# Closing norm of the stored rows interleaved with the last item's gate and result steps

### What does this kernel compute?

```python
def rmsnorm(x, g):
    y = x * lax.rsqrt(jnp.mean(x * x, axis=-1, keepdims=True) + EPS)
    return y * g
...
z2 = rmsnorm(h, norm2_g) * (1.0 + sc2) + sh2
h = h + g2 * moe(z2, ...)        # per expert: act(xb @ w_gu + b_gu) @ w_down + b_down, times the gate
return rmsnorm(h, final_g)
```

### Which lines change?

ScalarE now takes square and root of three row tiles ahead of the last item's sigmoids, takes the squares of tiles 3 to 7 between the sigmoids, and the five roots in one instruction behind the last sigmoid. VectorE scales three tiles ahead of the activations of the last item, and the other five between the unit results: one behind that of unit 3, two behind that of unit 2, two behind that of unit 1. The row of `final_g`, 512 KB when broadcast, is loaded into `gacc`, which is free by then, as soon as the item table is ready (near 440 us); before, it was loaded into a weight buffer near 1960 us. All loops and computations ahead of the last item are as they were.

```diff
-        final_g = big[:, SLOT_OF_PAIR[0], 0:D]
+        final_g = gacc.rearrange("p a n -> p (a n)")
+        ROWS_AHEAD = 3
...
             sp_.wait_ge(items_ready, 1)
+            sp_.dma_start(final_g, ins["final_g"].rearrange("(a n) -> a n", a=1).broadcast_to([P, D])
+                          ).then_inc(fing_in, SEMW)
...
-            sp_.wait_ge(freed[0], total)
-            sp_.dma_start(final_g, ins["final_g"].rearrange("(a n) -> a n", a=1).broadcast_to([P, D])
-                          ).then_inc(fing_in, SEMW)
...
-            units_down(act, units, sigmoid)
+            def square_row(t):
+                act.wait_ge(xr_in[t], 2 * SEMW)
+                if t:
+                    act.wait_ge(fin_sum, t)
+                act.activation(squared, h_rows[:, t, :], ACT.Square, accum_out=ssum[:, t:t + 1]).then_inc(fin_sum, 1)
+            def root_rows(t0, t1):
+                act.wait_ge(fin_sum, t1)
+                act.activation(srt[:, t0:t1], ssum[:, t0:t1], ACT.Sqrt, bias=eps[:, 0:1], scale=1.0 / D).then_inc(fin_root, 1)
             act.wait_ge(out_idx_made, 1)
-            for t in range(TT):
-                act.wait_ge(xr_in[t], 2 * SEMW)
-                act.activation(squared, h_rows[:, t, :], ACT.Square, accum_out=ssum[:, t:t + 1]).then_inc(fin_sum, 1)
-                act.wait_ge(fin_sum, t + 1)
-                act.activation(srt[:, t:t + 1], ssum[:, t:t + 1], ACT.Sqrt, bias=eps[:, 0:1], scale=1.0 / D
-                               ).then_inc(fin_root, 1)
+            act.wait_ge(z_made[1], total)
+            act.sem_inc(may_start, 1)
+            for t in range(ROWS_AHEAD):
+                square_row(t)
+                root_rows(t, t + 1)
+            by_units(act, units, 3, lambda: sigmoid(3))
+            for t in (3, 4):
+                square_row(t)
+            by_units(act, units, 2, lambda: sigmoid(2))
+            for t in (5, 6):
+                square_row(t)
+            by_units(act, units, 1, lambda: sigmoid(1))
+            square_row(7)
+            sigmoid(0)
+            root_rows(ROWS_AHEAD, TT)
...
-            activate_all(units, place, bias_at)
...
-            dve.wait_ge(fing_in, SEMW)
-            for t in range(TT):
-                dve.wait_ge(fin_root, t + 1)
-                dve.reciprocal(rstd[:, t:t + 1], srt[:, t:t + 1]).then_inc(fin_rstd, 1)
-                dve.wait_ge(fin_rstd, t + 1)
-                dve.scalar_tensor_tensor(out=h_rows[:, t, :], in0=h_rows[:, t, :], scalar=rstd[:, t:t + 1],
-                                         in1=final_g, op0=ALU.mult, op1=ALU.mult).then_inc(fin_made, 1)
-                if t in (1, 4, 7):
-                    by_units(dve, units, 3 - t // 3, lambda u=3 - t // 3: result_last(u))
-            result_last(0)
...
+            dve.wait_ge(fing_in, SEMW)
+            for t in range(ROWS_AHEAD):
+                dve.wait_ge(fin_root, t + 1)
+                dve.reciprocal(rstd[:, t:t + 1], srt[:, t:t + 1]).then_inc(fin_rstd, 1)
+                dve.wait_ge(fin_rstd, t + 1)
+                scale_row(t)
+            activate_all(units, place, bias_at)
...
+            by_units(dve, units, 3, lambda: result_last(3))
+            dve.wait_ge(fin_root, ROWS_AHEAD + 1)
+            dve.reciprocal(rstd[:, ROWS_AHEAD:TT], srt[:, ROWS_AHEAD:TT]).then_inc(fin_rstd, 1)
+            dve.wait_ge(fin_rstd, ROWS_AHEAD + 1)
+            scale_row(3)
+            by_units(dve, units, 2, lambda: result_last(2))
+            scale_row(4)
+            scale_row(5)
+            by_units(dve, units, 1, lambda: result_last(1))
+            scale_row(6)
+            scale_row(7)
             dve.wait_ge(finq_in, SEMW * 4)
             dve.sem_inc(may_start, 1)
-            units_down(dve, units, rescale)
+            result_last(0)
+            by_units(dve, units, 3, lambda: rescale(3))
+            by_units(dve, units, 2, lambda: rescale(2))
+            by_units(dve, units, 1, lambda: rescale(1))
+            rescale(0)
```

More of the change, by code:

```diff
@@ L2180, in _, with scale_row @@
             last_step(dve.tensor_copy(gate_cur, gate_of[:, bass.ds(last_item * UMAX, UMAX)]))
-            activate_all(units, place, bias_at)
+            dve.sem_inc(may_start, 1)
+            rescaled = counter(dve, "rescaled")
+            def scale_row(t):
+                dve.scalar_tensor_tensor(out=h_rows[:, t, :], in0=h_rows[:, t, :], scalar=rstd[:, t:t + 1],
+                                         in1=final_g, op0=ALU.mult, op1=ALU.mult).then_inc(fin_made, 1)
             def result_last(u):
@@ L2187, in result_last @@
                 dve.tensor_tensor(y_sb[:, u, :], y_sb[:, u, :], acc_q[:, u, :], ALU.add).then_inc(y_summed, 1)
-            dve.wait_ge(acc_out, prior * SEMW + SEMW * TT)
-            dve.wait_ge(accq_in, gathered * SEMW)
-            dve.wait_ge(fing_in, SEMW)
-            for t in range(TT):
-                dve.wait_ge(fin_root, t + 1)
-                dve.reciprocal(rstd[:, t:t + 1], srt[:, t:t + 1]).then_inc(fin_rstd, 1)
-                dve.wait_ge(fin_rstd, t + 1)
-                dve.scalar_tensor_tensor(out=h_rows[:, t, :], in0=h_rows[:, t, :], scalar=rstd[:, t:t + 1],
-                                         in1=final_g, op0=ALU.mult, op1=ALU.mult).then_inc(fin_made, 1)
-                if t in (1, 4, 7):
-                    by_units(dve, units, 3 - t // 3, lambda u=3 - t // 3: result_last(u))
-            result_last(0)
-            rescaled = counter(dve, "rescaled")
             def rescale(u):
@@ L2211, in rescale @@
                                          in1=final_q, op0=ALU.mult, op1=ALU.mult).then_inc(fixed_made, 1)
+            dve.wait_ge(fing_in, SEMW)
[5 more added lines that the diff above has]
+            activate_all(units, place, bias_at)
+            dve.wait_ge(acc_out, prior * SEMW + SEMW * TT)
+            dve.sem_inc(may_start, 1)
+            dve.wait_ge(accq_in, gathered * SEMW)
+            dve.sem_inc(may_start, 1)
+            by_units(dve, units, 3, lambda: result_last(3))
[9 more added lines that the diff above has]
+            scale_row(7)
             dve.wait_ge(finq_in, SEMW * 4)
             dve.sem_inc(may_start, 1)
-            units_down(dve, units, rescale)
+            result_last(0)
[3 more added lines that the diff above has]
+            rescale(0)
 _INS = ['x', 'c', 'ada_w', 'ada_b', 'norm1_g', 'w_in', 'conv_w', 'conv_b', 'lru_wr', 'lru_br', 'lru_wi', 'lru_bi',
```

### What does the profiler show before the change?

How to read it: one execution, slowest core, us unless ns; L and a number is a source line. 1 busy time by engine, 2 the same in 40 slices (tenths; PEclk the granted TensorE clock), 3 DMA queues, 4 the chain that set the end, 5 groups by cost and what they waited for, 6 DMA issues and landing times.

```text
span 2006.7 us, 54461 instructions
## 1 busy us (share of the span) xinstructions
PE 1923.5 (96%) x20484; PEld 803.7 (40%) x20485; DVE 991.3 (49%) x2309; ACT 359.2 (18%) x742; POOL 461.6 (23%) x498
## 2 busy tenths in 40 slices
PE   6999999969899899999999999999999999999996
PEld 4444445423333334343444343334433444334432
DVE  3577565255443445444545445544555444444435
ACT  4253122221101111111111111111111111111003
POOL 1200041033222222222231222222222222222221
PEclk9999999989999999999999999999999999999998
DMA  9433336141952945959495978979798797999995
GB/s 352 150 120 126 126 114 201 76 177 42 367 190 59 368 155 201 367 181 372 153 373 199 388 254 337 349 278 400 282 369 316 280 404 282 389 403 349 326 329 197
DMA packets 120672, 521.86 MB, mean 260 GB/s; under 512 B 14592, under 2 KB 40848, under 8 KB 71472
## 3 DMA queue, kind: packets, MB, share of 16 engines
q1 hardware_dynamic: 89264, 470.45, 60.0%
q0 software_dynamic: 31168, 50.78, 11.1%
q10 hardware_dynamic: 192, 0.06, 0.0%
HBM read 488.85 MB, written 32.78 MB: 260 GB/s over the span
## 4 chain that ended last, share of the span: by engine, by line
PE 89%; DMA 8%; DVE 2%; issue 1%; ACT 0%; DVEq 0%; ACTq 0%; POOL 0%; SPq 0%; POOLq 0%
PE psum L1410 45%; PE psum L1430 23%; PE psum L1121 6%; PE psum L1317 5%; DMA big<-in_exp_w_down_dram 4%; DMA big<-in_exp_w_gu_dram 3%; PE psum L1252 3%; PE psum L1173 2%; PE psum L1187 1%; PE psum L1361 1%; PE psum L1137 0%; PE psum L1373 0%; DMA big<-in_w_out_dram 0%; PE psum L1146 0%; PE psum L1245 0%
## 5 line engine op out<-in xcount | busy, mean ns | idle before, releaser
L1410 PE MATMUL psum<-big,r 128*32 128x512 f32 x9152 | 998.0, 594 | 16.4 <-DMA big<-in_exp_w_gu_dram 9.3
L1410 PEld LDWEIGHTS psum<-big,r 128*32 128x32 f32 x9152 | 291.7, 110 | 676.0 <-issue 654.0
L1430 PE MATMUL psum<-big,r 128*32 128x256 f32 x9152 | 509.2, 382 | 15.4 <-DVE r L2092 12.9
L767 POOL DMA_INDIRECT acc_rows<-r,scatter_idx x139 | 221.6, 1594 | 682.2 <-DVE r L2102 622.2
L1430 PEld LDWEIGHTS psum<-big,r 128*32 128x32 f32 x9152 | 293.2, 111 | 210.7 <-DVE r L2092 13.2
L998 ACT ACTIVATE r<-r,shift 128x128 f32<-128x128 f32 x368 | 150.9, 481 | 846.3 <-PE psum L1410 805.0
L2099 DVE TENSOR_TENSOR r<-psum,r 128x256 f32<-128x256 f32 x143 | 60.6, 424 | 266.7 <-PE psum L1430 265.7
L2077 DVE TENSOR_TENSOR r<-psum,r 128x256 f32<-128x256 f32 x143 | 60.4, 422 | 257.0 <-PE psum L1410 223.8
L2050 DVE STREAM_TRANSPOSE r<-r 128x1024 f32<-128x1024 f32 x46 | 95.9, 2086 | 170.7 <-issue 170.7
L756 POOL DMA_INDIRECT r<-hs_rows,gather_idx x143 | 142.8, 998 | 123.6 <-issue 123.6
L1008 ACT ACTIVATE r<-r 128x256 f32<-128x256 f32 x143 | 59.6, 416 | 477.1 <-DVE r L2083 477.1
(11 more groups left out here) (321 smaller groups left out, 1003.3 us busy)
## 6 DMA issues: line engine op xcount, KB each, us to landing
big<-in_exp_w_gu_dram SPq DMA_DIRECT2D x256, 1024.0 KB, 13.2
big<-in_exp_w_down_dram SPq DMA_DIRECT2D x128, 1024.0 KB, 16.7
big<-in_ada_w_dram SPq DMA_DIRECT2D x8, 2048.0 KB, 12.9
r<-bias_pack SPq DMA_DIRECT2D x128, 96.0 KB, 13.2
r<-in_x_dram SPq DMA_DIRECT2D x16, 512.0 KB, 9.4
big<-in_ada_w_dram SPq DMA_DIRECT2D x8, 1024.0 KB, 12.6
big<-in_w_in_dram SPq DMA_DIRECT2D x4, 2048.0 KB, 15.3
big<-in_w_out_dram SPq DMA_DIRECT2D x2, 2048.0 KB, 12.6
```

The lines of the kernel that those rows point to most:

```text
L767: pool.indirect_dma_start(acc_quarters, bass.IndirectOffsetOnAxis(ap=scatter_idx[:, u:u + 1], axis=0), y_sb[:, u, :], None, bounds_check=4 ...
L1410: last = pe.matmul(psum[32 * j:32 * j + 32, u, :].rearrange("p (a n) -> p a n", a=2), izT[:, k, u * UNIT:(u + 1) * UNIT], rhs[:, :, 256 * ...
L1430: ins_ = pe.matmul(psum[32 * i:32 * i + 32, DOWN_BANK[u], 0:256], actT[:, u, f, :], down_slab(f)[:, 256 * i:256 * i + 256], start=(f == 0) ...
```

### What were the times without the change?

| what | value |
|---|---|
| median of 3 timed runs | 2022.74 us |
| the profiled execution, its own time / its span | 2008.42 / 2006.7 us |
| TensorE busy | 1923.5 us (96%) |
| VectorE busy | 991.3 us (49%) |
| ScalarE busy | 359.2 us (18%) |
| one sum of squares of a row tile on ScalarE (L1047), with the read of the accumulator | 1.04 + 0.19 us |
| one root of a row tile on ScalarE (L1049) | 0.29 us |
| one reciprocal on VectorE (L2194) | 0.16 us |
| last write to the output by GpSimd (L826) begins | 1998.80 us |

### What happened to the run time?

Run time stayed within half a per cent, up by 0.21%.

The changed kernel takes 2027.93 us (median of 19 runs, 2025.57 to 2029.15). The kernel before, timed beside it, takes 2023.07 us (19 runs, 2020.80 to 2026.41). The ratio is 1.0021, with a 95% interval of 1.0015 to 1.0028. The change makes the kernel slower, by 0.2%: the medians lie 4.9 us apart, and the ratio, which lies a little under the quotient of the medians, puts it at 4.2 us (3.0 to 5.7). The prediction was 2020.6 us (2017.4 to 2023.0), faster.

What follows compares the result with a forecast made beforehand. TensorE was taken to set the pace for nearly the whole span, VectorE the stretch up to the last result. Activations 3.6 us later, then results and five scalings, end it 2.4 us earlier: 2020.6 us, range 2017.4 to 2023.0.

Steps and rivals of the forecast that it cites:

- VectorE bounds the end, from the last activation to the last result: Last item, 1975.15 to 1992.73: VectorE almost never idle, with eight row tiles of about 1.45 us and four results of 1.4 us.
- Three tiles ahead move the first activation 3.6 us later, as the rows land late: Before the last item's activations: tile 2 lands near 1962.3, square, root, reciprocal and scaling follow, activations begin at 1965.4.
- The four activations then run at VectorE's own pace, about 3.1 us each, 12.5 us in all: Last item's activations on VectorE: four at about 3.1 us each from 1965.4, ending near 1977.9.
- If each conditional sigmoid gets a load of its own, it is 4.2 us per unit and costs 1.7 us: ScalarE between the last item's sigmoids: squares and loads make 4.2 us per unit, eating about 1.7 us of the gain.
- TensorE does not wait, as it has unit 3 in time: Last item's down matmuls: TensorE needs unit 3 at 1971.64 and has it near 1968.5.
- The last result ends 2.4 us earlier: Last unit result on VectorE: ends near 1990.3 instead of 1992.7, a gain of 2.4 us, not three tiles' 4.3 us.
- What stands behind the last result stays: From the last unit result to the kernel's end: no change counted, the 2.4 us there taken as the gain.
- The early load of `final_g` costs 0 to 1.3 us, mostly absorbed: Early weight loads: 512 KB of final_g among them costs some 0 to 1.3 us at 400 GB/s, mostly absorbed.

### Why was the prediction wrong?

The main cause: in the changed kernel ScalarE loads a function table (1.28 us each) nine times in the last item. Six of these loads stand between the four sigmoids for which VectorE waits: one on each way from a sigmoid to the squares behind it, and one on each way back. VectorE waits 2.80, 2.82 and 1.59 us for the last three sigmoids, where it waited 0.35 us before. With one dummy sigmoid added, so that the same table is in place on every path, three loads are left, none of them between the sigmoids, and the kernel goes from 1.0021 of the kernel before (1.0015 to 1.0028) to 0.9984 (0.9975 to 0.9994). In the traces the last item falls from 63.3 to 57.3 us, against 58.9 us before.

Step by step, each step of the prediction first, in short:

- VectorE bounds the end, from the last activation to the last result. Right. It was busy 15.9 of 17.6 us there before, and 11.2 of 11.7 us with five tiles instead of eight.
- Three tiles ahead move the first activation 3.6 us later, as the rows land late. Right in kind, 1.2 us too small: it is 4.8 us later, counted from the start of the last item, VectorE's first instruction in it (1964.07 in the changed kernel). The third tile was put 14.5 us behind that start, and ScalarE took it 15.7 us behind it (1979.77), which is the 1.2 us:

```profile
1979.77 1.06 ACT L1049 ACTIVATE r<-r 128x1024 f32<-128x1024 f32 x1 [0.53 <-DMA r<-acc_rows]
```

Of these the wait for the tile is 0.53 us. Without it ScalarE would still have come 0.7 us later than was put: the table load ahead of the first root, which the prediction had beside VectorE's work, stands here between the first square and the root for which VectorE waits. In the kernel with the dummy sigmoid the third square also begins at 15.7 us, with no wait for its tile.

- The four activations then run at VectorE's own pace, about 3.1 us each, 12.5 us in all. **This is the step that failed.** They took 18.15 us. The sum had no term for loads and squares between the sigmoids. From one sigmoid to the next, where two squares stand between, it was 5.43 us: sigmoid 0.43, load 1.28, two squares 2.4, load 1.28. With the six loads between the sigmoids gone and everything else kept, it was 2.97 us and 12.00 us in all, so the pace named was right for a kernel without the loads.
- If each conditional sigmoid gets a load of its own, it is 4.2 us per unit and costs 1.7 us. This was the right danger, kept as a side case and sized too small: 1.1 us per unit above the pace of 3.1 us, where 2.5 us was measured (5.43 against 2.97 us), and 6.0 us in all. The squares get a load too. In the kernel before, a square runs behind a sigmoid without one (1973.38 behind 1973.05), so it can use the sigmoid's table. Here a conditional part stands between: where its one path ends in the root's table, or in the one loaded for the squares ahead, and the other in the sigmoid's, the table is not known when the program is built, and what comes behind it starts with a load. The kernel with the dummy sigmoid bears this out: with the same squares and conditional sigmoids, but one table on both paths, none of them has a load. The table that is loaded for a square is not the sigmoid's: the sigmoid of unit 0 comes right behind a square, with no branch between them, and has a load (1997.63). The Trainium skill, "ScalarE activation tables: per-element evaluation and per-set limits", section "Table sets in the compiler and the runtime", says that the compiler places the loads block by block. The trace agrees: six of the nine loads stand at the head of a block, inside a conditional part or right behind one, and the other three where the function changes within a block.
- TensorE does not wait, as it has unit 3 in time. True of unit 3 and unit 2. At 5.4 us per unit the slack was used up by the third: TensorE waited 1.76 us for unit 1 and 0.52 us for unit 0. With the six table loads gone its down matmuls ran in one piece of 14.00 us, as before the change.
- The last result ends 2.4 us earlier. Without the six loads it does, by 2.3 us (42.64 us behind the start of the last item, against 44.93). In the changed kernel it ends 3.75 us later.
- What stands behind the last result stays, so that the gain there is the gain of the kernel. This missed: it grew by 0.7 us, in the changed kernel and in the one with the dummy sigmoid alike (14.65 and 14.67, against 13.97 us). Two row tiles now come right before the last result, and GpSimd may write its rows only when the last store has landed. In the kernel with the dummy sigmoid the chain of waits shows this, from the scaling of the last tile to GpSimd's first write:

```profile
2003.95 2.48 DVE r L2209 x2
2006.43 0.02 issue
2006.45 2.72 DMA out_dram<-r
...
2010.65 0.46 POOL out_dram L827
```

- The early load of `final_g` costs 0 to 1.3 us, mostly absorbed. The kernel before with this load alone moved took 0.9999 of its time (0.9990 to 1.0008): no cost was seen.

The sum of the traces is thus +4.8 (later start) +4.8 (activations) -5.9 (results) +0.7 (end) = +4.4 us; timed, it is 4.2 us by the ratio and 4.9 us by the medians. The reordering by itself is worth 1.6 us in the traces, and the six table loads cost 6.0 us. Each difference comes from one execution of each kernel: two other executions with the order of before, one with the early load and one with six added table loads, have 14.4 and 14.5 us to the first activation where the first profile has 14.0, and 58.8 and 59.3 us for the last item where it has 58.9. So half a us is not to be read from them. For the kernel with the dummy sigmoid the timed runs give 2.4 us by the medians and 3.2 us by the ratio (1.2 to 5.1), which holds the 1.6 us of the traces; whether it gained more stays open.

### What carries over to other kernels?

When functions of different tables are moved among each other, count the table loads of the program as it is built, not those of the functions' order: behind a conditional part whose paths end in different tables, what follows began with a load here, even a sum of squares, which needs none behind a sigmoid otherwise. One tiny call of the function whose table the later runs can use, put ahead of the first branch, took six of nine loads and 6.0 us away here. And when an engine off the critical path gets work between two steps of one on it, hold its sum against the gap: here the gap is 3.0 us at TensorE's pace and 2.5 us at VectorE's; 2.4 us of squares fit without any delay to VectorE, 2.8 us of two loads and a small root delayed it by 0.3 us, and 5.0 us of squares and loads do not.

### What did the runs show that was not expected?

A switch of tables cost hardly more than its load of 1.28 us. In the changed kernel the sigmoid ends at 1984.29, the load runs from 1984.30, and the square starts at 1985.59. The Trainium skill, "ScalarE: Activation LUTs", section "What ACT_TABLE_LOAD costs", states about 1283 ns for the load, and the trace agrees. It adds a drain of about 1380 ns for a switch. This trace does not show one, and with it the step from sigmoid to sigmoid would be near 8.2 us by an estimate (5.4 and two drains), where 5.43 us was measured.

A load that stands where ScalarE is idle cost next to nothing. With a root of one column behind each of the last sigmoids of the kernel before, and so six more loads, ScalarE's busy time in the four activations rose from 3.33 to 11.64 us. From the start of the last item to the end of the activations it was 27.44 us, against 27.35 us, and the ratio was 0.9999 (0.9990 to 1.0008). In columns: stretch, length, and the busy time of TensorE, its weight loads, VectorE, ScalarE and GpSimd:

```profile
1979.54:1992.47 12.93, 12.93 (x160) 5.03 (x156) 10.32 (x28) 11.64 (x16) 0.00 (x0) 1.00 0.61 240
```
